# Weight items of 1 MB fetched as two contiguous halves, with rows of 4 KB instead of 8 KB

### What does this kernel compute?

```python
# one decoder layer, SEQ 512, D_MODEL 1024, FFN_HIDDEN 2816, float32
mod = silu(c) @ w_ada[l] + b_ada[l]
sh_m, sc_m, gt_m, sh_f, sc_f, gt_f = split(mod, 6)
h = rmsnorm(x, g_mix[l]) * (1.0 + sc_m[:, None]) + sh_m[:, None]
proj = h @ w_in[l]                      # q, k, v of two head groups and gates
o_a = moba_attention(qa, ka, va, tab_a)
k_cmp, v_cmp = compress(kc, w1, w2), compress(vc, w1, w2)
o_b = nsa_attention(qb, k_cmp, v_cmp, k_s, v_s, k_w, v_w, gates, tab_b)
x = x + gt_m[:, None] * (concatenate([o_a, o_b]) @ w_out[l])
h = rmsnorm(x, g_ffn[l]) * (1.0 + sc_f[:, None]) + sh_f[:, None]
gate, up = split(h @ w_gu[l], 2)
x = x + gt_f[:, None] * ((silu(gate) * up) @ w_down[l])
```

### What does the change do?

In HBM an item that was 128 rows of 8 KB (6 KB for the small gate and up items) becomes two arrays, one behind the other, of 128 rows of 4 KB (3 KB): the left halves of all rows, then the right halves. Each is fetched by a transfer of its own into the same columns of SBUF as before, so a slot's semaphore counts 32 for one item. Which data a reader waits for, and the buffers, stay. The last item, which came in two transfers with a stride of 8 KB between the rows, comes in two with contiguous sources. The reordering is done on the host, ahead of the kernel.

```diff
@@ -237,7 +237,13 @@
 
 
         main_slot = lambda j: j % 4
-        main_count = lambda j: 16 * (j // 4 + 1)
+        main_count = lambda j: 32 * (j // 4 + 1)
+
+        def halves_in(queue, place, width, src, s_):
+
+            for b in range(2):
+                c = width // 2 * b
+                queue.dma_start(place[:, c:c + width // 2], src[b]).then_inc(s_, 16)
 
 
 
@@ -267,9 +273,11 @@
         def f_sem(f):
             kind, i = order_f[f % NS]
             n = f // NS + 1
+
+            last = 16 * (f == N_F - 1)
             if kind == "w":
-                return s_m[i], 16 * (5 + n)
-            return s_ex[kind][i], 16 * n
+                return s_m[i], 32 * (5 + n) - last
+            return s_ex[kind][i], 32 * n - last
 
         def f_width(f):
             return 4 * FSTEP[f // KD] if f < N_GU else SLOT_W
@@ -335,7 +343,7 @@
                 if j >= 4:
                     sp.wait_ge(s_used, j - 3)
                 src = ada_e[j] if j < I_Q else wq[j - I_Q] if j < I_C else w1[j - I_C] if j < I_O else wo[j - I_O]
-                sp.dma_start(main[:, main_slot(j), :], src).then_inc(s_m[main_slot(j)], 16)
+                halves_in(sp, main[:, main_slot(j), :], SLOT_W, src, s_m[main_slot(j)])
 
             def next_offset(v):
 
@@ -386,10 +394,10 @@
 
                     sp.wait_ge(*dict(z=(s_pw, N_KV), c=(s_kc, 1), m=(s_pvA, 1), n=(s_pvB, 1))[kind])
                 if f < N_F - 1:
-                    sp.dma_start(f_slot(f)[:, 0:f_width(f)], f_src(f)).then_inc(f_sem(f)[0], 16)
+                    halves_in(sp, f_slot(f), f_width(f), f_src(f), f_sem(f)[0])
                 else:
                     for i, s_ in enumerate((f_sem(f)[0], s_last)):
-                        sp.dma_start(f_slot(f)[:, D * i:D * i + D], f_src(f)[:, D * i:D * i + D]).then_inc(s_, 16)
+                        sp.dma_start(f_slot(f)[:, D * i:D * i + D], f_src(f)[i]).then_inc(s_, 16)
 
             for f in range(N_F):
                 ffn(f)
@@ -1404,6 +1412,10 @@
     off = np.stack([b[g] for g in later])
     gain = folded(np.repeat(a["g_ffn"], TOK, 0))
 
+
+    in_halves = lambda m: m.reshape(m.shape[0], P, 2, -1).transpose(0, 2, 1, 3)
+    ada_e, wq, w1, wo, gu0, gu1, dn = map(in_halves, (ada_e, wq, w1, wo, gu0, gu1, dn))
+
     shared = {k: np.ascontiguousarray(v) for k, v in dict(
         oneh=buckets_by_distance(), rel=rel, off=off, gain=gain, ada_e=ada_e, ada_l=ada_l, wkv1=wkv1, wkv2=wkv2, wq=wq, w1=w1, wo=wo, gu0=gu0, gu1=gu1,
         dn=dn, wgl=wgl, w2=w2).items()}
```

### What did one profiled run look like?

One profiled execution on the slowest core, in us unless ns is written; L12 is line 12 of the kernel. 1 busy time (PEld: TensorE's weight loads), 2 busy tenths in 40 slices (PEclk: granted clock), 3 DMA queues, 4 the chain that ended last, 5 costly groups with the idle time before them and its releaser, 6 DMA issues.

```text
span 267.2 us, 3327 instructions; the slowest of 8 cores (264.3 to 267.2 us)
## 1 busy us (share of the span) xinstructions
PE 227.8 (85%) x1280; PEld 134.4 (50%) x1280; DVE 121.2 (45%) x223; ACT 88.2 (33%) x174; POOL 32.0 (12%) x57
## 2 busy tenths in 40 slices
PE   3277999979999999899998994994899999977664
PEld 0055776657855488476784652441333334444332
DVE  0535676647660975546946979804800001100002
ACT  5423233313741076819518545441200001000000
POOL 6004000000425303000201101100000000000000
PEclk9998999999999999999999999998599999999979
DMA  7999999999999999999999999999999999999981
GB/s 176 304 334 337 322 339 343 325 320 330 312 294 317 331 326 343 323 344 344 319 305 284 315 339 319 345 341 338 345 337 350 344 314 320 347 340 351 348 279 42
DMA packets 18512, 84.73 MB, mean 317 GB/s; under 512 B 2443, under 2 KB 3116, under 8 KB 12608
## 3 DMA queue, kind: packets, MB, share of 16 engines
q1 hardware_dynamic: 12552, 65.42, 74.8%
q0 software_dynamic: 5120, 18.17, 20.1%
q10 hardware_dynamic: 824, 0.92, 1.2%
HBM read 83.64 MB, written 0.33 MB: 314 GB/s over the span
## 4 chain that ended last, share of the span: by engine, by line
PE 61%; DMA 26%; DVE 8%; ACT 2%; issue 2%; SPq 1%; DVEq 0%
PE ps L1029 21%; PE ps L1294 13%; DMA main<-dn_dram 12%; DMA main<-ada_e_dram 9%; DMA xs<-xT_dram 4%; PE ps L1040 3%; PE ps L1171 3%; PE ps L1050 3%; PE ps L1224 3%; PE ps L1101 2%; PE ps L990 2%; PE ps L1128 1%; PE ps L1139 1%; DVE acc_l L744 1%; DVE L L888 1%
## 5 line engine op out<-in xcount | busy, mean ns | idle before, releaser
L1029 PE MATMUL ps<-whi,hhi 128*128 128x512 f32 x96 | 40.0, 417 | 1.2 <-ACT VB L581 1.2
L1029 PE MATMUL ps<-whi,hlo 128*128 128x512 f32 x96 | 37.6, 392 | 0.0
L1029 PE MATMUL ps<-wlo,hhi 128*128 128x512 f32 x96 | 37.5, 391 | 0.0
L744 DVE SCALAR_TENSOR_TENSOR acc_l<-ring_a,silc,acc_l 128x1024 f32<-128x1024 f32 x24 | 30.7, 1280 | 7.9 <-DMA ring_a<-ada_l_dram 7.4
L479 ACT ACTIVATE whi<-wraw 128x512 fp32r<-128x512 f32 (+1 forms) x20 | 14.2, 712 | 36.6 <-PE ps L1029 22.6
L1029 PEld LDWEIGHTS ps<-whi,hhi 128*128 128x128 f32 x96 | 18.2, 189 | 11.9 <-issue 6.1
L422 POOL DMA_DIRECT2D ring_a<-ada_l_dram x28 | 15.2, 548 | 72.5 <-DVE acc_l L744 47.9
L726 DVE TENSOR_TENSOR wlo<-wraw,whi 128x512 fp32r<-128x512 f32 (+1 forms) x20 | 15.8, 792 | 10.9 <-ACT whi L479 10.9
L1029 PEld LDWEIGHTS ps<-whi,hlo 128*128 128x128 f32 x96 | 18.0, 188 | 4.1
L1029 PEld LDWEIGHTS ps<-wlo,hhi 128*128 128x128 f32 x96 | 18.1, 189 | 3.2
L968 DVE TENSOR_TENSOR actn<-ps,sil 128x512 f32<-128x512 f32 (+1 forms) x3 | 1.9, 647 | 38.6 <-ACT sil L672 38.6
(11 more groups left out here) (185 smaller groups left out, 367.1 us busy)
## 6 DMA issues: line engine op xcount, KB each, us to landing
ring_a<-ada_l_dram POOLq DMA_DIRECT2D x28, 512.0 KB, 11.7
main<-ada_e_dram SPq DMA_DIRECT2D x8, 1024.0 KB, 23.0
main<-wq_dram SPq DMA_DIRECT2D x4, 1024.0 KB, 23.6
main<-w_dram SPq DMA_DIRECT2D x4, 1024.0 KB, 21.5
main<-wo_dram SPq DMA_DIRECT2D x4, 1024.0 KB, 15.1
ringz<-gu_dram SPq DMA_DIRECT2D x4, 1024.0 KB, 16.4
main<-gu_dram SPq DMA_DIRECT2D x4, 1024.0 KB, 23.2
main<-dn_dram SPq DMA_DIRECT2D x4, 1024.0 KB, 33.1
```

The source lines that it names most:

```text
L744: ins = STT(acc_l[:, :], w_, s_, acc_l[:, :], ALU.mult, ALU.add)
L1029: mm = MM(bank[:, :], H[h][:, kk, P * t:P * t + P], split(p, w)[:, c0:c0 + 512], start=(kk == 0 and i == 0), stop=(kk == KD - 1 and i == 2))
```

### How long did it take before?

| what | before |
|---|---|
| median of 3 runs | 271.12 us (270.76 to 271.72) |
| the profiled execution: its time, its span | 269.13 us, 267.2 us |
| spans of the 8 cores | 264.3 to 267.2 us |
| PE (matmul) busy | 227.8 us, 85% |
| DVE, ACT, POOL busy | 121.2, 88.2, 32.0 us |
| DMA | 18512 packets, 84.73 MB, mean 317 GB/s |
| packets under 8 KB | 12608 |
| q1 (SyncE), q0 (GpSimd): MB, share of the 16 engines | 65.42, 74.8%; 18.17, 20.1% |

### What did the forecast say?

The prediction took transfers to bound the kernel almost throughout. Only cheaper bytes in 4 KB packets counted: 271.1 - 0.7 = 270.4 us, range 266.5 to 274.5; faster 0.36, within 0.3% 0.36, slower 0.28.

### Did it help?

The kernel now needs 1.6% more time.

The change made the kernel slower: 275.76 us (274.38 to 276.10, 4 runs) against 271.42 us for the kernel before, timed beside it. The ratio is 1.0157, with a 95% interval of 1.0123 to 1.0191, so 3.3 to 5.2 us more. One of the four runs of before took 283.39 us in a slower state of the chip; the ratio leaves it out.

A forecast was written before the change was run, and what follows sets the result against it.

The forecast's parts named there:

- The end is bytes over rate: End of the kernel: a down projection transfer of 33.33 us lands at 259.3 of 267.2 us; the bytes stay.
- The price of a 4 KB row: Some 54.5 MB changing to 4 KB packets: 2.7 to 10 us saved at face value, a quarter of the smaller counted.
- The strongest other way: Whole kernel: more packets and completion writes lower the rate, 1.5% of 250 us more, giving 275 us; slower had chance 0.28.
- Issues off the path: SyncE's queue: 54 added issues of some 0.33 us, 18 us in all, against 32 us of waits, so not on the path.
- The first half priced at nothing: First half: smaller packets yield a larger share to the other queue's 512 KB items; total kept, so priced at nothing.

### Why was the prediction wrong?

**The cause, first.** In the FFN the kernel's end is bytes times the price of a byte on SyncE's queue, and rows of half the length raised that price. From 180 to 250 us the queue took 47.2 engine-us per MB with rows of 8 KB and 48.5 with rows of 4 KB, with the 16 engines fully busy both times. The means over the eight cores are 47.18 and 48.55. The FFN has 27 items of 1 MB and 8 of 768 KB, 34.6 MB: (48.55 - 47.18) x 34.6 / 16 = 3.0 us. With only the FFN's items halved the kernel lost 1.1% (0.75 to 1.45%) of 269.7 us, which is 3.0 us; with only the 20 items ahead of it halved it lost nothing (ratio 0.998 to 1.003). With the FFN's rows at 2 KB the price was 51.7, worth (51.7 - 47.2) x 34.6 / 16 = 9.7 us by the same sum, and the kernel lost 3.7%, 10.2 us.

What raises the price can be read from single rows. The most common duration of a row of 8, 4 and 2 KB was 309, 159 and 84 ns (59, 78 and 87% of the rows on SyncE's queue), in every stretch, and 4 KB rows had it on both queues. That is 75 ns for each 2 KB and 9 ns for each row, whatever its length; the rows of 6, 3 and 1.5 KB, at 234, 121 and 65 ns, fit it. The 34 further halves of the FFN are 4352 further rows on 16 engines, 2.4 us at 9 ns each, out of the 3.0 measured; at 2 KB it is 7.5 out of 10.2. The rest lies in the rows that took longer. In each of these variants the data lay in another order in HBM too, but the rows of 4 KB in which the kernel before fetches its last item, with a stride of 8 KB, also took 159 ns most often, and its 2 KB rows of key and value weights 84. That speaks for the length and against the order; a variant with 4 KB rows out of the old order throughout was not run.

| FFN rows | engine-us per MB, 180 to 250 us (8 cores) | the sum gives | measured loss |
|---|---|---|---|
| 8 KB | 47.2 | 0 | 0 |
| 8 KB, halves ahead of the FFN alone | 46.8 | -0.8 us | 0.1 us (-0.5 to 0.8) |
| 8 KB, at most 6 items under way | 47.3 | 0.3 us | none (-1.0 to 0.0 us) |
| 4 KB, FFN alone | 48.5 | 2.9 us | 3.0 us (2.0 to 3.9) |
| 4 KB, the whole change | 48.6 | 3.0 us | 4.3 us (3.3 to 5.2) |
| 4 KB, the whole layout, one transfer each | 48.3 | 2.4 us | 4.0 us (2.9 to 5.0) |
| 2 KB, FFN alone, one transfer each | 51.7 | 9.7 us | 10.2 us (8.7 to 11.6) |

The three profiles with 8 KB rows in the FFN have prices of 46.8 to 47.3, which is 1.1 us in the sum, so that 2.9 beside 3.0 is closer than the sum can promise. The two kernels with 4 KB rows everywhere lost 1.3 and 1.6 us more than it gives.

**"The end is bytes over rate" held.** A transfer of the down projection stood at the end of the chain of waits before and after, landing at 259.3 and at 264.8 us; the very last one landed at 261.8 and 267.3.

**The price of a 4 KB row was taken from the wrong queue, and this is the step that failed.** The forecast took the adaLN items on GpSimd's queue, already in rows of 4 KB, as the sample of the new layout: 44.6 and 46.7 engine-us per MB in two stretches of the first half, less than the 47.5 of SyncE's 8 KB rows, and so saw a small gain. On SyncE's own queue the price went the other way: before, an 8 KB row took 382 ns in the mean from 180 to 215 us, and with the change a 4 KB row took 198, twice that being 396. The packets' records of all cores show the two queues side by side: with the change, in the same stretch, a 4 KB row took 184 ns in the mean on GpSimd's queue. 159 ns was the most common there too; what differs is how many took over 207 ns, 9.5% on GpSimd's against 13.7% on SyncE's. So the lower mean was the queue's and not the length's, and the comparison changed the two at once. The forecast named this doubt and cut the gain to a quarter for it, but kept its sign, although a discount does not repair a wrong sign. Better witnesses stood in the trace of before. One is the most common duration, by which two rows of 4 KB cost 318 ns where one of 8 KB costs 309, on whichever queue. Another is SyncE's queue itself, which from 80 to 105 us carried rows of 2 KB beside those of 8 KB and took, on the slowest core, 0.593 x 16 x 25 / 4.73 = 50.1 engine-us per MB, against 47.5 in the last stretch; the stage changed too here, and over all eight cores it was 48.6, but within this stretch the 2 KB rows took 51.3 per MB and the 8 KB rows 47.5.

```profile
q1 hardware_dynamic: 1127, 4.73, 59.3%
```

**The strongest other way was the right one, nearly to the microsecond: 275 us, and 275.8 was measured.** But the microsecond was luck: its price came from two stretches (333 and 338 GB/s) with other queues and stages, it was charged on 250 us although the rows cost time only in the FFN, and one of its two parts is refuted, as completion writes and further transfers cost nothing that could be seen. With the small rows and still one transfer per item the ratio was 1.0147, against 1.0157 for the change, and the intervals overlap almost wholly.

**Issues off the path: held, though not at 0.33 us each.** The 54 further issues cost nothing that could be seen, by the same variant. In the FFN a median issue took 0.57 us before and 0.90 with the change, 42 and 78 us in all per core; five of them stand in the chain of waits ahead of the last transfer, from 239.6 to 244.8 us. From 236 to 246 us the DMA engines were 99% busy, so the queue had work all the same.

**The first half priced at nothing: held where it was tried.** With the halves in the items ahead of the FFN alone the ratio was 1.0005. The rate there was lower from 20 to 56 us (326 GB/s against 331, means over the cores) and from 107 to 140 us (323 against 326), and higher from 56 to 107 us (330 against 326), so that by 140 us 0.2 MB of 44.8 were missing. By then the FFN's transfers wait for TensorE, not for bytes, and what was lost is taken up: by 180 us the bytes were those of before.

**What is left of the loss.** The change lost 4.3 us (3.3 to 5.2), and the FFN's rows make some 3.0. In its profile the DMA engines were also 21% idle from 140 to 150 us (2% before), at 262 GB/s against 315, means over the eight cores: 0.53 MB less, or 1.6 us at 333 GB/s. TensorE's granted clock had dropped to 0.81 in stretches of some 7 to 15 us between 39 and 130 us, where before it was at 1.00 from 56 to 142 us; the projections, busy throughout, ended later, and the FFN's first transfer, which waits for them, was issued at 145.6 us on the slowest core and at 141.5 us on the fastest (140.0 to 141.9 before). The fastest core had no gap and a span of 266.4 us, the slowest one 272.5. But the fastest moved 368 GB/s from 140 to 150 us while the others idled, and from 150 to 250 us it fell behind like them: 33.0 MB against 33.8 before, and 32.7 to 33.3 on the other seven. This is read from one profile. With the same rows in single transfers, in a run without the gap (312 GB/s in that stretch), the loss was 1.47% all the same, so the gap is not needed for it. No variant in rows of whole partitions had the clock at 0.81 ahead of the FFN in its profile, so none shows what such a drop costs. Whether the change brings the earlier drops about, and what made the variant in single transfers lose about 1 us more than the FFN's halves alone, stays open; the intervals of the two overlap.

**Rivals that fell.** The amount under way: with 8 KB rows and at most six items under way the last item landed 19.0 us after its issue, as with the halves (20 us; 33 before), and the time was 0.9982 of before. The clock in the FFN: on one chip the kernel before had a mean clock of 0.935 and took 269.7 us, on another 0.978 and took 272.5, so the lower clock went with the shorter time. TensorE is not what ends that stage.

The Trainium skill, page "DMA: Bandwidth & Descriptors", section "Why small descriptors are slow (HBM only)", has a fixed cost of about 3 cycles a packet, where a cycle moves 32 bytes. This case's traces agree in direction. By the page's figures, an estimate, 4 KB rows would cost (128 + 3) x 2 / (256 + 3), 1.2% more, and 2 KB rows 3.5%; the traces show 2.9% and 9.5% in the price, and the measurement decides.

### What carries over to other kernels?

Where the last stage is bound by transfers, the length of a row is part of the price of a byte: the end moves by the share that the bytes of that stage have, while the same change ahead of it can be free. Take the price of a layout from the same queue and stage; a sample on another queue changes two things at once, and a discount for the doubt does not mend its sign. Look at the most common duration of a row of each length before the mean, which the few long rows move. Twice the issues, or half the bytes under way, cost nothing here as long as the DMA engines stayed fully busy.

### What did the runs show of the hardware?

- A row of a transfer from HBM has a fixed cost of 9 ns beside 75 ns for each 2 KB: the most common durations of rows of 8, 6, 4, 3, 2 and 1.5 KB were 309, 234, 159, 121, 84 and 65 ns.
- Transfers that write 64 of the 128 partitions run far below the others, even if two of them together cover all: with each item in two of these and 8 KB rows kept, an 8 KB row took 544 ns instead of 382, the mean rate was 228 GB/s (249 in one stretch of 44 us), and the kernel took 376.1 us, 1.40 times before. The Trainium skill, page "SBUF — State Buffer", section "Door 1: The DMA port swizzle (why `[64,N]` ≈ `[32,N]`)", says that partitions 0 to 63 reach 8 of 16 ports, with 196 GB/s measured for 1 MB and some 218 as the limit; the 228 here, with other transfers in between, is near it, and the 249 is above it. Where halves are wanted, they are cut along the row.
- Rows of one length cost less in the mean on GpSimd's queue than on SyncE's: 4 KB at 184 and 198 ns in the same stretch, and 4 to 8% less in the stretches ahead of it. 159 ns was the most common on both, and fewer took much longer on GpSimd's; why is open.
- TensorE's granted clock has a level of 0.81 beside full speed (1.00, 2.4 GHz) and half (0.50, 1.2 GHz). With the change, core 0 had 0.81 from 72 to 84 us and 0.50 from 188 to 194 us. In the FFN it stood at 0.80 to 0.81 from 182 to 260 us on one chip and was absent from both profiles on another. The Trainium skill, page "TensorE: Matmul & The Clock Gate", section "Seeing it yourself", names a peak-current limiter at 13/16 that takes in a whole die. The level agrees. The die does not quite: with the whole layout in single transfers, cores 6 and 7 had a mean clock of 0.932 and 0.936 while cores 4 and 5 of the same die had 0.972 and 0.981, and from 200 to 260 us core 4 was at 1.00 and core 6 at 0.81.

```profile
72.00:84.00 12.00, 12.00 (x74) 7.14 (x75) 5.15 (x8) 4.97 (x10) 6.80 (x10) 0.81 1.03 313
188.00:194.00 6.00, 3.51 (x13) 1.66 (x14) 5.12 (x8) 2.14 (x3) 0.00 (x0) 0.50 1.01 349
```
```profile
core 4: 267.3 us, clock 0.972
core 5: 270.2 us, clock 0.981
core 6: 271.5 us, clock 0.932
core 7: 271.0 us, clock 0.936
```
